# Expert selection of a PEER layer in six pieces between dot products, one one-hot pass for both index halves, and row maxima kept negated

### What does this kernel compute?

```python
def peer_ffn(x, w_q, sub_keys, u, v):
    ...
        q = (xc @ w_q).reshape(PEER_CHUNK, PEER_HEADS, 2, PEER_DKEY // 2)
        s = jnp.einsum('chpk,hpnk->chpn', q, sub_keys).astype(f32)
        sv, si = lax.top_k(s, PEER_TOPK)
        cand = sv[:, :, 0, :, None] + sv[:, :, 1, None, :]
        cand_idx = si[:, :, 0, :, None] * PEER_NKEYS + si[:, :, 1, None, :]
        cv, ci = lax.top_k(cand.reshape(PEER_CHUNK, PEER_HEADS, PEER_TOPK * PEER_TOPK), PEER_TOPK)
        e = jnp.take_along_axis(cand_idx.reshape(PEER_CHUNK, PEER_HEADS, -1), ci, axis=-1)
        gate = jax.nn.softmax(cv, axis=-1)
        h = jax.nn.gelu(jnp.einsum('cd,chkd->chk', xc, u[e]).astype(f32))
        return jnp.einsum('chk,chkd->cd', (gate * h).astype(xc.dtype), v[e])
    ...
# attention, each branch:  s = q.k * scale + bias;  p = softmax(s)
```

### Which lines change?

Three parts. (1) The selection is cut into six pieces. Pieces 0 to 2 (first list, second list, their sums) of unit n+2 stand after rows 11, 13 and 15 of unit n; pieces 3 to 5 (top 16 of the sums, comparison, lookup) of unit n+1 stand after rows 0, 2 and 4 of unit n. ScalarE takes the gate's exponentials of unit n+1 at row 2 of unit n; before it took those of unit n+2 at row 12. The first units keep the whole selection in one block. (2) Both halves of the index are compared, multiplied and summed in one pass of 512 elements each instead of two of 256. (3) The attention's score pass multiplies by -1 and takes the minimum, so it writes the negated maximum itself; the separate negation goes, and the exponential reads its input with scale -1.

```diff
@@ -68,8 +68,8 @@
     def __init__(self, eng, sem):
         self.eng, self.sem, self.per, self.k, self.base = eng, sem, None, 0, 0
 
-    def begin(self, index):
-        self.k = 0
+    def begin(self, index, done=0):
+        self.k = done
         self.base = 0 if self.per is None else index * self.per
 
     def run(self, ins):
@@ -88,7 +88,8 @@
 
 
 HEAD_PARTS = {0: (0, 1, 2, 3), 1: (4,), 3: (5,), 5: (6,), 7: (7,)}
-J_SCORES, J_PREPARE = 8, 12
+J_SCORES, J_GATE = 8, 2
+PIECE_AT = {11: 0, 13: 1, 15: 2, 0: 3, 2: 4, 4: 5}
 
 PREPARE_2 = (1, 3)
 
@@ -208,8 +209,8 @@
         s_cut = at(191, P)
         cand = at(191.5, 256)
         cand_cut = at(192.5, 256)
-        onehot = at(193.5, 256)
-        picked = at(194.5, 256)
+        onehot = at(191.5, 512)
+        picked = at(193.5, 512)
         g_fin = at(76, D)
 
         w2v = sb("w2v", [P, 2, HD])
@@ -711,7 +712,7 @@
                         act.activation(v, v, ACT.Exp).then_inc(s_ex, 1)
                     else:
                         v = map_buf(m)[:, 0:P * (i + 1)]
-                        act.activation(v, v, ACT.Exp, bias=nmax[:, m:m + 1],
+                        act.activation(v, v, ACT.Exp, bias=nmax[:, m:m + 1], scale=-1.0,
                                        accum_out=ssum[:, m:m + 1]).then_inc(s_ex, 1)
 
             def turned_maps(n):
@@ -835,8 +836,8 @@
                         step(*places[(n, j)])
                     if dense and (n, j) == PREPARE_2:
                         gate_exps(2, 2)
-                    if prep and j == J_PREPARE and not (isinstance(n, int) and n == 0):
-                        gate_exps(n + 2, (slot + 2) % 4)
+                    if j == J_GATE and not (isinstance(n, int) and n in (0, 1, NU - 1)):
+                        gate_exps(n + 1, (slot + 1) % 4)
                 weights(n, slot)
 
             head(0, P)
@@ -1272,9 +1273,8 @@
                                         ALU.subtract).then_inc(s_sm, 1)
                     else:
                         bt = bias0[:, hb, :] if g == 0 else bias1[:, lb % 2, SEQ - w:SEQ]
-                        link(v.tensor_tensor_reduce(buf[:, 0:w], b[:, 0:w], bt, 1.0, LOWEST, ALU.add, ALU.max,
-                                                    smax[:, m:m + 1]))
-                        v.tensor_scalar(nmax[:, m:m + 1], smax[:, m:m + 1], -1.0, None, ALU.mult).then_inc(s_sm, 1)
+                        v.tensor_tensor_reduce(buf[:, 0:w], b[:, 0:w], bt, -1.0, -LOWEST, ALU.add, ALU.min,
+                                               nmax[:, m:m + 1]).then_inc(s_sm, 1)
 
             def combine(n):
 
@@ -1337,39 +1337,78 @@
                 pick.run(v.max_index(n_idx[:, 8:16], n_val[:, 8:16], cut))
                 held()
 
-            def prepare(n, slot):
-
-                dve.wait_ge(s_sc, n + 1)
-                held()
-                pick.begin(n)
-                for c in range(2):
-                    top16(s_sb[:, c, :], s_cut, top_s[:, c, :], top_i[:, c, :])
+            top_done, pick_done = [0], [0]
+
+            def lists(n, c):
+
+                if c == 0:
+                    dve.wait_ge(s_sc, n + 1)
+                    held()
+                pick.begin(n, c * top_done[0])
+                top16(s_sb[:, c, :], s_cut, top_s[:, c, :], top_i[:, c, :])
+                top_done[0] = pick.k // (c + 1)
+
+            def sums_of_lists(n):
+
                 c3 = cand.rearrange("p (a b) -> p a b", a=TOPK)
                 ins = v.tensor_tensor(c3, top_s[:, 0, :].unsqueeze(2).to_broadcast([P, TOPK, TOPK]),
                                       top_s[:, 1, :].unsqueeze(1).to_broadcast([P, TOPK, TOPK]), ALU.add)
                 ins.then_inc(s_topk, 1)
                 dve.wait_ge(s_topk, n + 1)
                 held()
+
+            def best(n, slot):
+
                 if not (isinstance(n, int) and n < 4):
 
                     dve.wait_ge(s_vmm, (n - 3) * VP)
                     dve.wait_ge(s_vdv, (n - 3) * VD)
                     held()
+                pick.begin(n, 2 * top_done[0])
                 top16(cand, cand_cut, cv[:, slot, :], ci[:, :])
                 v.tensor_scalar(ncv[:, slot:slot + 1], cv[:, slot, 0:1], -1.0, None, ALU.mult).then_inc(s_ex_in, 1)
+                pick_done[0] = pick.k
+
+            def compare(n):
+
+                pick.begin(n, pick_done[0])
                 pick.note(v.tensor_scalar(cab[:, 0, :], ci[:, :], 4, None, ALU.logical_shift_right))
                 pick.run(v.tensor_scalar(cab[:, 1, :], ci[:, :], 15, None, ALU.bitwise_and))
-                o3 = onehot.rearrange("p (a b) -> p a b", a=TOPK)
-                p3 = picked.rearrange("p (a b) -> p a b", a=TOPK)
-                for c in range(2):
-                    pick.run(v.tensor_tensor(o3, cab[:, c, :].unsqueeze(2).to_broadcast([P, TOPK, TOPK]),
-                                             iota16[:, :].unsqueeze(1).to_broadcast([P, TOPK, TOPK]), ALU.is_equal))
-                    pick.run(v.tensor_tensor(p3, o3, top_i[:, c, :].unsqueeze(1).to_broadcast([P, TOPK, TOPK]), ALU.mult))
-                    pick.run(v.tensor_reduce(eab[:, c, :], p3, AX_X, ALU.add))
+                o3 = onehot.rearrange("p (q b) -> p q b", q=2 * TOPK)
+                q = cab[:, :, :].rearrange("p c k -> p (c k)")
+                pick.run(v.tensor_tensor(o3, q.unsqueeze(2).to_broadcast([P, 2 * TOPK, TOPK]),
+                                         iota16[:, :].unsqueeze(1).to_broadcast([P, 2 * TOPK, TOPK]), ALU.is_equal))
+
+            def choose(n, slot):
+
+                pick.begin(n, pick_done[0] + 3)
+                p3 = picked.rearrange("p (q b) -> p q b", q=2 * TOPK)
+                pick.run(v.tensor_tensor(picked.rearrange("p (c k b) -> p c k b", c=2, k=TOPK),
+                                         onehot.rearrange("p (c k b) -> p c k b", c=2, k=TOPK),
+                                         top_i[:, :, :].unsqueeze(2).to_broadcast([P, 2, TOPK, TOPK]), ALU.mult))
+                pick.run(v.tensor_reduce(eab[:, :, :].rearrange("p c k -> p (c k)"), p3, AX_X, ALU.add))
                 pick.end()
                 v.scalar_tensor_tensor(eidx[:, slot, :], eab[:, 0, :], float(NKEYS), eab[:, 1, :],
                                        ALU.mult, ALU.add).then_inc(s_prep, 1)
                 dve.wait_ge(s_prep, n + 1)
+
+            def piece(k, n, slot):
+
+                if k < 2:
+                    lists(n, k)
+                elif k == 2:
+                    sums_of_lists(n)
+                elif k == 3:
+                    best(n, slot)
+                elif k == 4:
+                    compare(n)
+                else:
+                    choose(n, slot)
+
+            def prepare(n, slot):
+
+                for k in range(6):
+                    piece(k, n, slot)
 
             def add_out(t, c):
 
@@ -1497,8 +1536,12 @@
                         prepare(1, 1)
                     if dense and (n, j) == PREPARE_2:
                         prepare(2, 2)
-                    if prep and j == J_PREPARE and not (isinstance(n, int) and n == 0):
-                        prepare(n + 2, (slot + 2) % 4)
+                    k = PIECE_AT.get(j)
+                    first = isinstance(n, int) and n == 0
+                    if k is not None and k < 3 and prep and not first:
+                        piece(k, n + 2, (slot + 2) % 4)
+                    if k is not None and k >= 3 and not first and not (isinstance(n, int) and n in (1, NU - 1)):
+                        piece(k, n + 1, (slot + 1) % 4)
                     if dense and (n, j) in places:
                         step(*places[(n, j)])
                 weight(n, slot)
```

### What did one profiled run look like?

How to read it: one execution, slowest core, us unless ns; L and a number is a source line. 1 busy time by engine, 2 the same in 40 slices (tenths; PEclk the granted TensorE clock), 3 DMA queues, 4 the chain that set the end, 5 groups by cost and what they waited for, 6 DMA issues and landing times. The chain is left out here.

```text
span 1888.8 us, 17718 instructions
## 1 busy us (share of the span) xinstructions
PE 1388.5 (74%) x4249; PEld 735.8 (39%) x4249; DVE 1293.9 (69%) x3251; ACT 328.0 (17%) x980; POOL 1136.0 (60%) x1036
## 2 busy tenths in 40 slices
PE   7999955777776778889878776667676667565566
PEld 3467644444333444445434332323232323232222
DVE  1103348888678787888856877777777777777763
ACT  3002312122022222222212111111111011010002
POOL 0000026577776455666645777777777777777773
PEclk9999876788988888899888888878787888788878
DMA  8623049899999789999897999999999999999997
GB/s 254 172 64 143 1 152 352 289 355 384 404 403 398 254 305 333 351 357 330 327 395 262 382 383 382 369 384 365 386 364 380 366 399 367 404 358 358 363 377 257
DMA packets 215709, 610.43 MB, mean 323 GB/s; under 512 B 29024, under 2 KB 78345, under 8 KB 215478
## 3 DMA queue, kind: packets, MB, share of 16 engines
q0 software_dynamic: 147456, 536.94, 75.2%
q1 hardware_dynamic: 68150, 72.40, 11.7%
HBM read 606.61 MB, written 6.06 MB: 324 GB/s over the span
## 5 line engine op out<-in xcount | busy, mean ns | idle before, releaser
L1143 PE MATMUL bank<-arena 128*128 128x512 f32 x1536 | 827.1, 683 | 324.3 <-DMA arena<-in_peer_v,eidx 143.9
L606 POOL DMA_INDIRECT arena<-in_peer_u,eidx x512 | 564.0, 1101 | 509.5 <-DVE eidx L1370 263.8
L1450 DVE CUSTOM_DVE_ANT_0 arena<-arena 128x1024 f32<-128x1024 f32 x512 | 611.4, 1224 | 180.6 <-DMA arena<-in_peer_u,eidx 171.9
L606 POOL DMA_INDIRECT arena<-in_peer_v,eidx x512 | 570.6, 1114 | 225.3 <-issue 136.2
L1143 PEld LDWEIGHTS bank<-arena 128*128 128x128 f32 x1536 | 316.3, 218 | 737.8 <-issue 651.8
L660 ACT ACTIVATE arena<-bank 128x256 f32<-128x256 f32 (+6 forms) x198 | 83.8, 431 | 719.1 <-PE bank L963 198.9
L1456 DVE SCALAR_TENSOR_TENSOR arena<-arena,wgt 128x1024 f32<-128x1024 f32 x128 | 164.9, 1288 | 20.9 <-DMA arena<-in_peer_v,eidx 20.1
L1041 PEld LDWEIGHTS bank<-arena 128*128 128x128 f32 x768 | 130.4, 218 | 54.8 <-issue 48.6
L1041 PE MATMUL bank<-arena 128*128 128x128 f32 (+1 forms) x768 | 150.3, 342 | 0.0
L983 PE MATMUL bank<-arena 128*128 128x64 f32 (+1 forms) x400 | 62.9, 294 | 88.3 <-DVE arena L1320 60.9
L824 ACT ACTIVATE arena<-arena,wgt 128x128 f32<-128x128 f32 x384 | 115.7, 388 | 20.6 <-DVE wgt L1476 19.3
(11 more groups left out here) (143 smaller groups left out, 1009.4 us busy)
## 6 DMA issues: line engine op xcount, KB each, us to landing
arena<-in_peer_w_q SPq DMA_DIRECT2D x24, 1024.0 KB, 14.9
arena<-in_w_out SPq DMA_DIRECT2D x2, 4096.0 KB, 25.8
arena<-in_peer_u,eidx POOLq DMA_INDIRECT x512, 6.9
arena<-in_peer_v,eidx POOLq DMA_INDIRECT x512, 6.9
arena<-in_w_in SPq DMA_DIRECT2D x7, 1024.0 KB, 5.2
arena<-in_w_out SPq DMA_DIRECT2D x8, 512.0 KB, 9.5
bias_copies<-bias_rows SPq DMA_DIRECT2D x1, 3840.0 KB
arena<-in_peer_sub_keys SPq DMA_DIRECT2D x24, 128.0 KB, 18.7
```

The lines of the kernel that those rows point to most:

```text
L606: g.indirect_dma_start(ring[:, j % RING, :], None, table, bass.IndirectOffsetOnAxis(eidx[:, slot, j:j + 1], 0)).then_inc(sems[j % RING], 16)
L1143: ins = mm(ps[c][:, :], diag[:, pe_rows(j), :], v_ring[:, j % RING, c * 512:(c + 1) * 512], start=j == 0, stop=j == TOPK - 2)
L1450: v.tensor_tensor_reduce(r, r, hx_of(t), 1.0, 0.0, ALU.mult, ALU.add, hdot[:, slot % 2, j:j + 1]).then_inc(s_dot, 1)
```

### How fast was the old version?

| what | us |
| --- | --- |
| median of three | 1889.42 |
| lowest, highest | 1874.78, 1895.53 |
| the profiled execution | 1890.57 |
| its span | 1888.8 |

### What was predicted before the run?

The prediction took the 16 DMA engines to bound the kernel from 1100 us on and VectorE to limit most units between 300 and 1100 us. 15 + 10 + 2 (before 300 us) = 27 us gave 1862 us; predicted 1863, range 1840 to 1886.

### Did it help?

The edit saved 3.2% of the run time.

The changed kernel took 1827.11 us (median of five, 1815.08 to 1829.03) against 1884.95 us for the kernel before in the same comparison: ratio 0.968, 95% interval 0.964 to 0.973. The profiled execution is the shortest of the five (1815.08 us, span 1813.3 us) and that of the kernel before one of its longer ones (1890.57 us), so two traces can differ by more than the medians do.

The account below looks back on a forecast made before the run.

Parts of the forecast that it names:

- the 10 us for cutting up the block: Between 300 and 1100 us: pieces of at most 3 us free U slots in time, 10 us of GpSimd's 124.2 us wait.
- the zero for everything behind 1100 us: From 1100 us on: DMA engines 0.99 busy at 376 GB/s, so VectorE's savings only become longer waiting for U rows.
- the 15 us for removed work: Between 300 and 1100 us: negations 12.5 us and one-hot passes 9 us off VectorE; of these 21 us, 15 counted.
- A one-hot pass of 512: In VectorE's selection: should take about 0.687 us, like the 512-wide add; three replace six 256 passes of 0.425 us.
- The later indices: Next unit's indices ready at row 4, half a unit later; first gather goes only after row 8, so nothing new waits.
- The way to be slower: About 13 dense units: VectorE asks for scores at row 11, losing 2 us per wait; about 1910 us; slower by over 1%: 0.06.
- The bound of 64 us: Between 300 and 1100 us: the same bytes at 376 GB/s would take 736 us, so at most 64 us comes back.

### Why was the prediction wrong?

The kernel was forecast at 1863 us, 27 us faster, and took 1827 us, 58 us faster. The direction was right; three of the steps that gave the size failed: the 10 us for cutting up the block, the zero for everything behind 1100 us, and the 15 us for removed work.

**The main cause.** VectorE makes the expert selection of a coming unit (a unit is one head for one tile of tokens, 32 in all) in one block of 11 us. Cutting this block into six pieces between dot products is the whole gain. The pieces alone, with VectorE's work as before, took 0.969 (0.966 to 0.972) of the time before, the full change 0.968. It acts in two ways.

**What the block did where attention runs.** The prediction put the pieces at 10 us. It asked only how long the eight ring slots for gathered rows of U last while VectorE is away. With the pieces alone the trace is 44 us shorter up to the weights of unit 13, and 28.8 of them are in units 6 to 11, which carry attention of two tiles. There GpSimd, which issues the gathers, waited 24.9 us less for dot products that free U slots, so this term alone was more than twice too small, and 10.1 us less for V slots that TensorE frees, which had no term at all. What was missed is that TensorE waits for VectorE too: each attention step needs VectorE to empty a PSUM bank or to prepare a softmax before the next can go on. Before, one block of 11 us made TensorE wait 8.86 us at a stroke, TensorE then came late with its V products, and GpSimd waited for V slots behind it (4.37 us) after it had waited for U slots (6.28 us). Moving the unchanged block behind the attention step that followed it, two lines changed over and no work removed, took 0.993 (0.989 to 0.996) of the time; GpSimd's waits for V slots in units 6 to 11 fell from 26.0 to 6.7 us, and those for dot products did not fall. The list of waits showed this before the change: 60.7 us in 7 waits of TensorE for the attention sums on VectorE, long single waits, the mark of a block and not of a busy engine. The pieces also move ScalarE's exponentials of the gate from the 13th to the 3rd of the 16 dot products of a unit; no run moved those alone, so what that adds is not known.

**DMA engines 0.99 busy, so nothing to gain from 1100 us on.** This was wrong, and the busy share of the DMA engines had misled. With the pieces only in the units without attention the kernel took 0.987 (0.982 to 0.991), 24 us less, though the DMA share there had been 0.99 before. The true pace there is GpSimd's issue of gathers: 568 gathers of 1.13 us on average and 0.30 us between them are 812 of the 817 us. A gather instruction takes 0.94 us alone and up to 1.99 us when it begins under a dot product of VectorE. After the block VectorE catches up with dot products back to back, and 59 gathers took over 1.9 us; with the pieces 22 to 26 did. When the dot product was replaced by a sum of equal length with one SBUF input instead of two (the multiplication and the write-back left out), the kernel fell by 2.2% with the block still in, the DMA rate of that stretch rose from 375 to 396 GB/s, and there the pieces were worth 6.5 us instead of 22 us. None of 327 gathers that began under such a sum was lengthened, against 267 of 276 under dot products. That makes the overlap the cause of this part.

The Trainium skill, page "SBUF — State Buffer", section "Who interferes with whom", says that a VectorE instruction with two SBUF inputs contends with a GpSimd instruction that reads SBUF, since its second input comes over a shared read interface. The trace agrees: under one-input selection passes and adds with one input in PSUM the gathers stayed at 0.94 us, under dot products with both inputs in SBUF they did not. The Trainium skill, page "Perfetto Trace Analysis", section "What 'DMA-bound' means", separates DMA engines from the sequencer that issues to them; here the issuer was at its limit while the engines' share read 0.99.

**Work taken from VectorE, 15 us.** The prediction counted 15 us for three one-hot passes of 512 in place of six of 256, and for the separate negation of the softmax maximum that goes. This was wrong while the block stays: both together gave 0.9996 (0.997 to 1.002). VectorE was busy for 10.7 us less in units 6 to 11 but idle for 7.3 us more, and TensorE's stalls behind the block stayed (31.0 us against 34.4 us). The negated maximum alone is worth about 8 us (0.995, 0.993 to 0.998). On top of the pieces, both parts shortened units 6 to 11 by 16 us in one profiled execution, the shortest of its five (295.6 against 312.0), yet the medians of whole runs (1827 and 1824 us) do not differ. Units 14 to 31 took longer with both parts, 805.7 against 795.1 us. The single pass need not be the reason, for with two passes and the negated maximum they took 804.3 us; what it is stays open. That run took 0.966 (0.962 to 0.971) of the time before, which does not tell what the single pass is worth.

**What held.** A one-hot pass of 512 takes 0.69 us, as read from the add of the same width. The later indices delay no gather: GpSimd's only wait for indices is that of the first unit. The way to be slower, VectorE waiting for scores now that it asks for them one dot product earlier, did not come: VectorE waited for scores once, for 10.5 us at the start, as before (10.7 us). Its price, 13 times 2 us, would have given about 1915 us and not 1910. The bound of 64 us for the stretch with attention was not passed (59 us between the weights of units 0 and 13 in the two traces), but by luck: it took 376 GB/s for all that the DMA engines can move, and they moved 396 GB/s and 401 GB/s in the runs with the one-input sum. The other error was to treat it as the bound of everything.

### What carries over to other kernels?

In a program where several engines go through one interleaved order, a long block on one of them costs what the others can't do behind it; look for few, long waits of every engine for that one, and cut the block or put it behind the hand-over before taking single operations out of it. A DMA share of 0.99 is no proof of full DMA engines: add up the issuing engine's instruction time and its gaps, and where they fill the stretch, see what makes single issues long. Work taken off an engine can be worth nothing while stalls behind a block on it set the pace, as it was here.

### What did the runs show of the hardware?

- A gather instruction issued by GpSimd takes 0.94 us, but 1.98 to 1.99 us if it begins just after the start of a VectorE operation of 1.2 us with both inputs in SBUF; its length followed from the end of that operation (558 of 569 gathers within 0.03 us with the pieces alone). Under VectorE's passes with one SBUF input it stayed at 0.94 us (0 of 327 lengthened under the 1024-wide sum, 0 of 25 under 512-wide adds with the other input in PSUM).
- The gathers that escaped had begun right with the operation: in the kernel before, the 9 under a dot product within 0.04 us of its start, and 49 of the 93 under an addition of a V row within 0.08 us.
- The spacing can fall into step: 1.98 us and a gap of 0.30 us are two dot products of 1.15 us start to start, so the next gather meets the start of a dot product again (1129.96 and 1132.25 us in the trace before).
- At a DMA share of 0.99 to 1.02 the rate ranged from 375 to 401 GB/s in units 14 to 31 of different kernels, with a plateau at 409 to 410 GB/s in 20 us slices, where the share read 1.03.
- The mean granted clock of TensorE in units 6 to 11 was 0.87 with the block, 0.92 with the pieces alone and 0.95 in the changed kernel, while TensorE's busy time there was 274.0, 275.5 and 266.3 us.
